# Turning normed rows and attention output with transposing DMAs from ScalarE's queue

## The diff under test

Each `xnb` group is turned by one `dma_start_transpose` that ScalarE issues right behind the norm, straight into `xnT`; each `ybn` block by one that ScalarE issues at the steps `K_YT` of the mixer. The transposes of TensorE, the copies of VectorE and the PSUM bank `pst` are gone. ScalarE's norm waits, before it writes `xnb` again, for the transfer of two groups back; the matmul stages wait for the transfers. Each group of unit m+2 for gu1 is normed inside dn2, where the first used to be normed near the end of gu2; the loads of its rows move back by one slab. The hunks left out take the same calls and waits out of other places.

```diff
@@ -38,7 +38,7 @@
 K_S = [1, 8, 15, 19, 22, 25, 29, 32]
 K_E = [k + 1 for k in K_S]
 K_PV = [4, 15, 18, 22, 25, 29, 32, 36]
-K_YT = [20, 27, 34, 44]
+K_YT = [19, 26, 33, 40]
 
 
...
@@ -506,11 +500,11 @@
                 if m + 2 < NU:
                     if kind == "gu2" and s == 8:
                         load_xs(m + 2, 0)
-                    if kind == "gu2" and s == 10:
+                    if kind == "dn2" and s == (1 if m == 0 else 0):
                         load_xs(m + 2, 1)
-                    if kind == "dn2" and s == (1 if m == 0 else 0):
+                    if kind == "dn2" and s == (2 if m == 0 else 1):
                         load_xs(m + 2, 2)
-                    if kind == "dn2" and s == (2 if m == 0 else 1):
+                    if kind == "dn2" and s == (3 if m == 0 else 2):
                         load_xs(m + 2, 3)
 
             e.dma_start(PAR[:, :, 0:NPIN], par_d[:, :, :]).then_inc(s_prep, 16)
...
@@ -613,12 +607,16 @@
                     e.wait_ge(s_wx, 4 * m + t + 1)
                     src = XR[m % 2][:, t, :]
                 if q >= 2:
-                    e.wait_ge(s_tr, q - 1)
+                    e.wait_ge(s_xt[(q - 2) % 4], 16 * ((q - 2) // 4 + 1))
                 ss, rs = SA[:, q % 4:q % 4 + 1], SA[:, 4 + q % 4:5 + q % 4]
                 step(e.activation(XNB[q % 2][:], src, AF.Square, scale=1.0 / 32.0, accum_out=ss))
                 step(e.activation(rs, ss, AF.Ln, bias=EPS))
                 step(e.activation(rs, rs, AF.Exp, scale=-0.5))
                 e.activation(XNB[q % 2][:], src, AF.Copy, scale=rs).then_inc(s_xn, 1)
+                if kind == "P1" and m >= 2 and t == 0:
+                    e.wait_ge(s_gu, 44 * f2(m - 2) + 44)
+                e.wait_ge(s_xn, q + 1)
+                e.dma_start_transpose(XN[m % 2][:, :, t * 128:(t + 1) * 128], XNB[q % 2][:]).then_inc(s_xt[t], 16)
 
             def gate(f, j):
                 g = f * NJ + j
...
                     e.wait_ge(s_ybu, 8 * m + i + 1)
                     if b > 0:
-                        e.wait_ge(s_ytr, b)
+                        e.wait_ge(s_yt[(b - 1) % 4], 16 * ((b - 1) // 4 + 1))
                     step(e.activation(YBN[:], YB[:], AF.Square, scale=512.0 ** -0.5, accum_out=ss))
                     step(e.activation(rs, ss, AF.Ln, bias=EPS))
                     e.activation(rs, rs, AF.Exp, scale=-0.5).then_inc(s_ybr, 1)
+                if k in K_YT:
+                    blk = K_YT.index(k)
+                    e.wait_ge(s_ybn, 4 * m + blk + 1)
+                    e.dma_start_transpose(XN[m % 2][:, 2:6, blk * 128:(blk + 1) * 128],
+                                          YBN[:]).then_inc(s_yt[blk], 16)
 
             def fill(it, half, idx):
                 for m, k in fills(it, half, idx):
...
@@ -803,8 +806,6 @@
                     if j % 2 == 0:
                         begin(slab(kind, m, j // 2))
                     background(it, ph, j)
-                    if kind == "gu2" and j == 18 and m + 2 < NU:
-                        prenorm("P1", m + 2, 0)
 
             def downs(kind, m, it, ph):
                 f = f1(m) if kind == "dn1" else f2(m)
@@ -817,8 +818,9 @@
                     background(it, ph, u)
                     if kind == "dn1" and (4 <= u < 7 or (u == 7 and m == 0)):
                         prenorm("PM", m, u - 4)
-                    if kind == "dn2" and m + 2 < NU and u in (0, 2, 5):
-                        prenorm("P1", m + 2, {0: 1, 2: 2, 5: 3}[u])
+                    at = (0, 1, 4, 6) if m == 0 else (0, 1, 3, 5)
+                    if kind == "dn2" and m + 2 < NU and u in at:
+                        prenorm("P1", m + 2, at.index(u))
 
             def wouts(m):
                 for u in range(8):
...
@@ -915,12 +917,6 @@
                         if u >= 2:
                             e.wait_ge(s_bgst[1], 16 * (u // 2))
                         convert(CB[1][:], STG[st_buf[j]], 1, kind, q, s_bgd)
-
-            def turned_in(kind, m, t):
-                q = 4 * pn(kind, m) + t
-                e.wait_ge(s_tr, q + 1)
-                e.tensor_copy(XN[m % 2][:, :, t * 128:(t + 1) * 128],
-                              turned(TB).rearrange("p (k c) -> p k c", k=8)).then_inc(s_tev, 1)
 
             def gate(f, j):
                 g = f * NJ + j
...
@@ -1106,11 +1102,6 @@
                     e.wait_ge(s_ybr, b + 1)
                     e.wait_ge(s_ybu, 2 * b + 2)
                     e.tensor_scalar(YBN[:], YB[:], SA[:, 26 + b % 2:27 + b % 2], None, ALU.mult).then_inc(s_ybn, 1)
-                if k - 1 in K_YT:
-                    blk = K_YT.index(k - 1)
-                    e.wait_ge(s_ytr, 4 * m + blk + 1)
-                    e.tensor_copy(XN[m % 2][:, 2:6, blk * 128:(blk + 1) * 128],
-                                  turned(PB)[:, 0:512].rearrange("p (k c) -> p k c", k=4)).then_inc(s_yt, 1)
 
             def fill(it, half, idx):
                 for m, k in fills(it, half, idx):
...
@@ -1176,23 +1160,14 @@
                 for u in range(8):
                     if u < 2:
                         begin(slab("wout", m, u))
-                    if u == 2 and m < LAST:
-                        turned_in("PM", m + 1, 2)
                     merged(m, u)
-                    if u == 5 and m < LAST:
-                        turned_in("PM", m + 1, 3)
                     if u % 2 == 1:
                         merged_x(m, u // 2)
-                if m == LAST:
-                    for t in range(NT):
-                        turned_in("P2", m, t)
 
             def wins(m):
                 if m == 0:
                     halo(0)
                     setup()
-                    turned_in("PM", 0, 2)
-                    turned_in("PM", 0, 3)
                 for u in range(14):
                     if u == 0:
                         begin(slab("win", m, 0))
...
@@ -1237,20 +1206,15 @@
                 else:
                     e.wait_ge(s_slab[i % RING], 16 * plain[i])
 
-            def turn(kind, m, t):
-                q = 4 * pn(kind, m) + t
-                e.wait_ge(s_xn, q + 1)
-                if q > 0:
-                    e.wait_ge(s_tev, q)
-                p = turned(TB)
-                for k in range(7):
-                    e.transpose(p[:, k * 128:(k + 1) * 128], XNB[q % 2][:, k * 128:(k + 1) * 128], IDB[:])
-                e.transpose(p[:, 896:1024], XNB[q % 2][:, 896:1024], IDB[:]).then_inc(s_tr, 1)
+            def turned(kind, m):
+
+                for t in range(NT):
+                    e.wait_ge(s_xt[t], 16 * (pn(kind, m) + 1))
 
             def gates(kind, m, it, ph):
                 f = f1(m) if kind == "gu1" else f2(m)
                 x = XN[m % 2]
-                e.wait_ge(s_tev, 4 * pn("P1" if kind == "gu1" else "P2", m) + 4)
+                turned("P1" if kind == "gu1" else "P2", m)
                 for j in range(NJ):
                     p = j % 2
                     if p == 0:
@@ -1285,11 +1249,8 @@
 
             def downs(kind, m, it, ph):
                 f = f1(m) if kind == "dn1" else f2(m)
-                turns = {0: 0, 2: 1, 4: 2, 7: 3}
                 for u in range(8):
                     hh, t = u // 4, u % 4
-                    if kind == "dn2" and m + 2 < NU and u in turns:
-                        turn("P1", m + 2, turns[u])
                     for mm, k in fills(it, int(ph[1]), 22 + u):
                         mix(mm, k)
                     if u in (0, 2):
...
@@ -1349,16 +1304,9 @@
 
             def wins(m):
                 x = XN[m % 2]
-                if m == 0:
-                    turn("PM", 0, 2)
-                    turn("PM", 0, 3)
-                e.wait_ge(s_tev, 4 * pn("PM", m) + 4)
+                turned("PM", m)
                 for u in range(14):
                     s, o = UNITS[u]
-                    if m > 0 and u in (3, 6, 8, 11):
-                        turn("P2", m - 1, (3, 6, 8, 11).index(u))
-                    if m == 0 and LAST > 0 and u in (4, 8, 12):
-                        turn("P1", 1, u // 4 - 1)
                     i = slab("win", m, s)
                     if u in (0, 2, 6, 10):
                         ready(i)
...
@@ -1395,32 +1341,16 @@
                     e.wait_ge(s_ybu, 8 * m + 1)
                 elif k in (9, 11, 13, 15):
                     e.wait_ge(s_gtr, 4 * m + (k - 7) // 2)
-                elif k in (18, 20):
-                    e.wait_ge(s_ybu, 8 * m + k // 2 - 7)
-                elif k == 22:
-                    e.wait_ge(s_yt, 4 * m + 1)
-                elif k == 25:
-                    e.wait_ge(s_ybu, 8 * m + 4)
-                elif k == 27:
-                    e.wait_ge(s_ybu, 8 * m + 5)
-                elif k == 29:
-                    e.wait_ge(s_yt, 4 * m + 2)
-                elif k == 32:
-                    e.wait_ge(s_ybu, 8 * m + 6)
-                elif k == 34:
-                    e.wait_ge(s_ybu, 8 * m + 7)
-                elif k == 36:
-                    e.wait_ge(s_yt, 4 * m + 3)
```

(44 more changed lines are left out.)

## The program it belongs to

```python
for l in range(DEPTH):                       # DEPTH = 2, x is (8, 4096, 1024) float32
    x = x + 0.5 * rms_norm(swiglu(rms_norm(x, ffn1_pre_g[l]), ffn1_w_gu[l], ffn1_w_down[l]), ffn1_post_g[l])
    hn = rms_norm(x, mix_pre_g[l])
    proj = hn @ w_in[l]                      # 1024 -> 1792: groups A, B and C
    y_a = ...                                # RG-LRU, 256 wide
    y_b = sliding_window_attention_sinks(q, k, v, attn_sinks[l])   # 512 wide, window 128
    y_c = ...                                # convolution with 31 taps, 256 wide
    y = jnp.concatenate([rms_norm(y_a, ...), rms_norm(y_b, ...), rms_norm(y_c, ...)], axis=-1)
    x = x + rms_norm(y @ w_out[l], mix_post_g[l])
    x = x + 0.5 * rms_norm(swiglu(rms_norm(x, ffn2_pre_g[l]), ffn2_w_gu[l], ffn2_w_down[l]), ffn2_post_g[l])
# swiglu: 1024 -> 2 x 2816 -> 1024
```

## Baseline

| what | value |
|---|---|
| time, three runs | 5114.84 us median (5099.22 to 5362.76) |
| profiled execution, its own time | 5106.06 us |
| its span, slowest core | 5104.5 us (cores 5038.5 to 5104.5) |
| TensorE matmul busy | 4768.0 us, 93% |
| TensorE busy in the first six of 40 equal slices; in the others | 6, 5, 8, 8, 7, 7 tenths; 9 or 8 tenths |
| VectorE busy | 2885.2 us, 57% |
| ScalarE busy | 3071.0 us, 60% |
| granted TensorE clock, mean of each core | 0.975 to 0.982 |
| HBM traffic | 188 GB/s over the span |
| chain that ended last | PE 68%, DMA 11%, ACT 9%, issue 6%, DVE 5% |

### Its profile

The page is one execution under the profiler, slowest core; times in us unless marked ns, Lnnn a source line. Parts: engine busy times, 40 slices in busy tenths (PEclk is TensorE's granted clock), DMA queues, the critical chain, the costliest instruction groups (busy, mean ns, idle before and its releaser), DMA issues.

```text
span 5104.5 us, 77501 instructions; the slowest of 8 cores (5038.5 to 5104.5 us)
## 1 busy us (share of the span) xinstructions
PE 4768.0 (93%) x23744; PEld 2172.9 (43%) x23744; DVE 2885.2 (57%) x4855; ACT 3071.0 (60%) x5781; POOL 2.0 (0%) x10
## 2 busy tenths in 40 slices
PE   6588779999999999999999999999999999999989
PEld 2234234444444444444444444444444444444434
DVE  3274544746557465664747556464755646565653
ACT  5366545656656665666657656565655656566553
POOL 0000000000000000000000000000000000000000
PEclk9799889999999999999999999999999999999999
DMA  9734675676756667575676635335343533544333
GB/s 293 243 143 157 241 250 193 210 237 200 245 175 220 217 202 243 202 229 178 206 248 203 208 140 186 144 137 191 141 183 141 186 145 136 187 145 178 133 128 112
DMA packets 187731, 964.09 MB, mean 189 GB/s; under 512 B 21056, under 2 KB 21056, under 8 KB 113600
## 3 DMA queue, kind: packets, MB, share of 16 engines
q1 hardware_dynamic: 187328, 959.13, 55.4%
HBM read 843.71 MB, written 115.34 MB: 188 GB/s over the span
## 4 chain that ended last, share of the span: by engine, by line
PE 68%; DMA 11%; ACT 9%; issue 6%; DVE 5%; SPq 1%; ACTq 0%; DVEq 0%
PE psf L1283 37%; PE psf L1309 21%; DMA stage<-w_gu 4%; PE psf L1382 3%; DMA stage<-w_dn 3%; ACT xnb L618 2%; PE psf L1335 2%; DMA stage<-w_win 2%; PE pss L1458 1%; PE pss L1456 1%; PE pst L1247 1%; PE psp L1492 1%; DVE yc L1023 1%; ACT sg L630 1%; DVE tma L961 1%
## 5 line engine op out<-in xcount | busy, mean ns | idle before, releaser
L1283 PE MATMUL psf<-xnT,ring 128*128 128x512 bf16 x11264 | 2545.6, 384 | 109.2 <-DVE ring L887 54.8
L1283 PEld LDWEIGHTS psf<-xnT,ring 128*128 128x128 bf16 x11264 | 1101.7, 99 | 1465.8 <-issue 227.2
L1309 PE MATMUL psf<-ring,hT 128*128 128x512 bf16 x5632 | 1257.1, 383 | 53.6 <-DVE ring L890 27.9
L930 DVE TENSOR_TENSOR sg<-sg,psf 128x512 f32<-128x512 f32 x704 | 483.3, 687 | 816.6 <-ACT sg L631 814.0
L1309 PEld LDWEIGHTS psf<-ring,hT 128*128 128x128 bf16 x5632 | 549.7, 99 | 717.7 <-issue 92.9
L629 ACT ACTIVATE sg<-psf 128x512 f32<-128x512 f32 x704 | 418.5, 595 | 552.6 <-PE psf L1283 484.0
L1023 DVE SCALAR_TENSOR_TENSOR yc<-cin,par,yc 128x512 f32<-128x512 bf16 x960 | 676.8, 746 | 0.0
L933 DVE TENSOR_TENSOR hT<-sg,psf 128x512 bf16<-128x512 f32 x704 | 484.2, 688 | 89.6 <-PE psf L1283 18.4
L639 ACT ACTIVATE junk<-psf 128x512 bf16<-128x512 f32 x256 | 151.9, 593 | 629.8 <-PE psf L1309 629.5
L631 ACT ACTIVATE sg<-sg 128x512 f32<-128x512 f32 x704 | 443.3, 630 | 66.5 <-ACT sg L630 2.6
L630 ACT ACTIVATE sg<-sg 128x512 f32<-128x512 f32 x704 | 443.4, 630 | 65.6 <-ACT sg L629 1.1
(11 more groups left out here) (195 smaller groups left out, 3411.1 us busy)
## 6 DMA issues: line engine op xcount, KB each, us to landing
ring<-scr_gu SPq DMA_DIRECT2D x330, 1024.0 KB, 6.7
ring<-scr_dn SPq DMA_DIRECT2D x120, 1024.0 KB, 5.5
stage<-w_gu SPq DMA_DIRECT2D x147, 512.0 KB, 7.0
ring<-scr_win SPq DMA_DIRECT2D x60, 1024.0 KB, 7.1
ring<-scr_dn SPq DMA_DIRECT2D x60, 768.0 KB, 4.7
stage<-w_dn SPq DMA_DIRECT2D x75, 512.0 KB, 8.5
ring<-scr_wout SPq DMA_DIRECT2D x30, 1024.0 KB, 5.2
scr_gu<-ring SPq DMA_DIRECT2D x22, 1024.0 KB, 7.9
```

The source lines that it names most:

```text
L930: e.tensor_tensor(sg, sg, FB[2 * p][:], ALU.mult).then_inc(s_gmul, 1)
L1283: i = e.matmul(FB[2 * p + u][:], w[:, o:o + 128], x[:, kc, :], start=kc == 0, stop=kc == 7)
L1309: mm = e.matmul(FB[t][:], HT[:, j, t * 128:(t + 1) * 128], RS[i % RING][:, jl * 512:(jl + 1) * 512], start=j == 0, stop=j == NJ - 1)
```

## Expected

TensorE, busy for 93% of the span, was taken to bound the main part; 5115 us less 258 us removed, plus 50 us discount and 25 us DMA latency, gave 4932 us. Predicted: 4935 us, range 4840 to 5210 us.

## On the chip

The kernel now needs 5.1% more time.

The changed kernel takes 5370.77 us (median of 4 runs) against 5113.15 us (median of 4): 1.0506 times as long, 95% interval 1.046 to 1.0551. Some medians contain executions in which one half of the chip ran at a lower clock; the ratios and the traces leave those out, and of the changed kernel three are left, 5358.93, 5361.25 and 5380.29 us.

The account below looks back on a forecast made before the run.

Parts of the forecast that it names:

- the sum: Whole kernel: 5115 us less 258 us leaving TensorE's path, plus 50 us discount and 25 us DMA latency, giving 4932 us.
- the rival that I named: Transposing DMAs hold DMA engines or ScalarE some 10 us; TensorE waits, about 5350 us; slower by over 2%: 0.23.
- TensorE sets the pace, so what counts is what leaves its stream: Main part of the run: TensorE busy for 93% of the span, so only work removed from it counts.
- 2 us for each of 256 issues would fit: ScalarE's queue: busy for 60%, so issuing 256 transposing DMAs at 2 us each was taken to fit.
- 190 us of transposes and 68 us of waits leave: TensorE's stream: 190 us of transposes, plus 53 and 15 us of idle time before them, go; 258 us at most.
- 25 us for the DMAs' latency, above all at the start and the end: Row groups whose next stage starts at once wait for a transposing DMA's latency: 25 us added.
- There is room on the DMA engines: DMA engines: 58 MB beside 959 MB at 55.4% use adds 3.4 points, or 17 at five times that rate.
- The clock: TensorE's granted clock in the main part of the run: at the upper level, with no term for a change.

## Review

### Why the prediction was wrong

I had predicted 4935 us (4840 to 5210), faster, with 0.23 for slower; the time was 5371 us. The step that failed is ScalarE's: the sum has no term for the time that its queue is held by issuing the DMAs, and the runs showed the largest loss, 167 us, in `wout` and `win`, where the chain of work runs through ScalarE and each issue holds it. The outcome lies near the rival that I named (about 5350 us), and by half of its mechanism: ScalarE was held and late, though by some 1.25 us a DMA and not by 10 us, except for three. That the number is near is luck: the rival's words, 2 us for each of 256 DMAs more than is saved, would give 5115 + 512 = 5627 us, and its 5350 us is 0.9 us for each.

**The main cause.** In the stretch from the end of `dn1` through `wout` to `win`, ScalarE's serial chain (square of a finished PSUM bank, norm of the rows, next square) sets when VectorE frees the banks that TensorE writes next. Each transposing DMA issued there holds ScalarE for 1.25 us, and about 1.5 us pass between the norm and its next work. The backlog of a few norms comes out as a wait of TensorE (5.59 us in one `wout`) and then as a lower granted clock (0.85 over the stage; 24 matmuls in 7.51 us, not 5.34 us). In the changed kernel `wout` and `win` were 167 us longer (mean of the cores). With the 128 row groups of this stretch turned by TensorE again, a `wout` took 17.0 us again (23.1 us in the changed kernel) and a `win` 28.7 us (32.4 us), and 132 of the 231 us lost in all stages came back. That the DMAs of these groups cost it is shown by that run. That it is by the hold of ScalarE rests on the trace and on a second run: with no DMA at all, but ScalarE held 1.4 us behind each norm of the kernel before, the time rose by 4.3%, and 157 us of the rise lay in `wout` and `win`. It did not repeat the change exactly (55 and 102 us there, 111 and 56 us in the change, and 57 us in `dn1`, which the change did not lengthen), so what share of the 167 us is the hold alone stays open.

**The second cause.** The rows for the next `gu1` are needed at once when `dn2` ends. Their last transposing DMA takes about 2.6 us from issue to last packet when it has the DMA engines to itself, but up to 24 us beside a burst of 1 MB weight loads; TensorE waited 168.9 us for landings in front of `gu` stages, in 13 waits on the slowest core, up to 22.7 us each. With these 64 groups back on TensorE, `dn2` was back at 42.4 us and 67 us of the stages' 231 us came back; with the third weight load of the next `gu1` (and what is queued behind it) held back until it had landed, its last packet came at most 6.9 us after the issue and `dn2` was even shorter than before, though `gu1` gave 55 us back.

**The start.** Of the 231 us, 51 us lie in the first unit, and 13 us more lie ahead of the first large matmul, outside the stages. At the very start, on the slowest core, one issue held ScalarE for 10.2 us, the landing of an earlier transpose kept the buffer `xnb` from it for 13.7 us, and ScalarE's casts of the first weights came behind both. The first large matmul began at 28.7 us again (40.6 us in the changed kernel, mean of the cores) with the rows for `gu1` turned by TensorE.

**The steps of the prediction, one by one.**

- "TensorE sets the pace, so what counts is what leaves its stream": true of the FFN stages and false around `wout`. The trace of the kernel before shows so by stage: in one `wout` TensorE was busy for 15.33 of 17.60 us, while ScalarE was busy for 12.54 us and in a serial chain. I had judged ScalarE by its average, busy for 60%, and written that 2 us for each of 256 issues would fit. This is the step that failed. The price was even below that (1.25 us for most, 1.4 us in the mean of all 256), and it did not fit, since 128 of the 192 row groups fall in the second half of `dn1`, `wout` and `win`, some 65 us of each unit, where there is no slack. The sum had nothing for it; the 167 us lost in `wout` and `win` are 1.3 us for each of these 128 groups.
- "190 us of transposes and 68 us of waits leave": mis-sized. Recorded durations of matmuls overlap (seven transposes stand from 3561.94 to 3562.49 us in the trace of the kernel before, the eighth from 3562.33 us), so the two lines' busy times count some time twice. What a row group is worth is seen where TensorE did not wait: a `dn2` of the changed kernel with its four groups gone and no late landing took 41.0 us, not 42.7 us, so 0.43 us a group, 82 us for 192. Over the whole run TensorE was rid of some 108 us (its busy time fell by 32 us although slower matmuls added an estimated 76 us), not 190 us. The waits were no gain either: TensorE's idle time between the first and the last large matmul grew by 263 us, mostly in `wout` (95 us), `dn2` (107 us) and `win` (62 us).
- "25 us for the DMAs' latency, above all at the start and the end": mis-sized. Landing took 3.0 to 28.1 us with a median of 5.1 us, and it hit the steady units, not only the start and the end: `dn2` alone lost 82 us in the mean of the cores.
- "There is room on the DMA engines": true as an average (the transposes' queue took 7.2% of them, the loads' queue stayed at 55.2%, and `dn1` and `gu2` were 11 and 18 us shorter than before, so the traffic did not slow every stage) and beside the point, because the transposing packets of 256 bytes go out among the others' of 5 KB on average and are needed just when a burst of loads runs. The Trainium skill, page "DMA: Bandwidth & Descriptors", section "Issuing engines are not separate DMA queues", says that DMAs started by different engines run on the same 16 DMA engines and interleave; the trace agrees (1.4 us alone, 10.7 to 20.5 us with over 2 MB beside it). The same section calls the issuing engine's time for starting a DMA usually small relative to the DMA itself; here it was 1.25 us on ScalarE beside 1.4 us of packets, and the measurement decides.
- The clock, which I had taken as given, added to both: in one `wout`, `win` and `dn2` of the changed kernel the granted clock was 0.85, 0.89 and 0.89, where the same stages before had 1.00 (2.4 GHz), and over the run the slower matmuls cost an estimated 76 us more. Waiting did not always bring it down: with only the rows for `gu1` back on TensorE, a `win` took 31.7 us, with TensorE busy for 25.08 us of it, at 1.00.

### What to carry to other kernels

Before work is moved to an engine "with room", look at the stage in which it lands, not at the engine's share of the span: there, follow the chain from that engine to the release of the next PSUM bank, and add the time of issuing a DMA as if it were an instruction of that engine. A transfer that is needed at once at a stage's start would have to be issued ahead of the burst of large loads, or early by its whole latency beside them (here up to 24 us, not 2.6 us); no run tried either, and holding the loads back instead gave 55 of 91 us away again. And price a group of small matmuls by how much shorter a stage in which TensorE never waits is without it, not by its busy time.

### What the runs showed of the hardware

- Issuing one transposing DMA of 128x1024 or of 128x512 bf16 held ScalarE's queue for nearly the same time (1248 and 1276 ns median), so between these two sizes it does not go by the bytes; 39 of the 256 issues took over 1.5 us, the longest 10.2 us.
- With little other traffic, one transposing DMA moved 256 KB in 1.4 us from first to last packet, which is 186 GB/s; beside more than 2 MB of other traffic it took 10.7 to 20.5 us. The Trainium skill, page "Advanced Engine Details and Errata", section "X-Bar Transpose (TRN2)", expects 350 to 400 GB/s per NeuronCore; for a single transfer of this size the measurement decides.
- ScalarE held for 1.4 us behind each of 192 norms (269 us) cost about 220 us of the kernel's time (179 to 263), although ScalarE was busy for only 60% of the span without it.
